# Score masks between the X and T evictions of a chunked RWKV-7 inversion

### What does this kernel compute?

```python
def step(s, inp):
    r_t, w_t, k_t, v_t, kk_t, b_t = inp
    sa = jnp.einsum('bhvk,bhk->bhv', s, kk_t)
    s = (s * w_t[:, :, None, :] - sa[..., None] * b_t[:, :, None, :]
         + v_t[..., None] * k_t[:, :, None, :])
    y = jnp.einsum('bhvk,bhk->bhv', s, r_t)
    return s, y
```

### What does the change do?

On VectorE the masks of the next pair's first cell move from behind the T copy of level 3 to before it, and those of the second cell from behind the T copy of level 4 to before that of level 5. The preparation jobs of places x3 and x5 move behind the T copies: to t3, and to the new place t4 (behind all that follows the T copy of level 4). No operation is added or dropped.

```diff
--- before.py
+++ after.py
@@ -1424,16 +1424,16 @@
                 take_job(name, t, c)
 
 
-        FIRST = {(0, "t1"): ("s00",), (0, "t2"): ("s01",), (0, "x3"): ("h0", "c00"), (0, "x4"): ("c01", "o00", "o01"),
-                 (0, "x5"): ("s10",), (0, "t5"): ("inv", "s11"), (1, "t1"): ("h1", "c10", "c11"), (1, "t2"): ("o10",), (1, "x3"): ("o11", "s20"),
-                 (1, "x4"): ("s21",), (1, "x5"): ("h2", "c20"), (2, "t1"): ("c21", "o20"), (2, "t2"): ("o21",), (2, "x3"): ("u0",),
-                 (2, "x4"): ("n0",), (2, "x5"): ("u1",), (2, "t5"): ("u2",), (3, "t1"): ("k0",), (3, "t2"): ("n1",), (3, "x3"): ("k1",),
-                 (3, "t3"): ("f", "n2"), (3, "x4"): ("k2",)}
-        LATER = {(0, "t5"): ("inv", "s00"), (1, "t1"): ("s01",), (1, "t2"): ("h0", "c00"), (1, "x3"): ("c01", "o00"), (1, "x4"): ("o01", "s10"),
-                 (1, "x5"): ("s11",), (1, "t5"): ("h1", "c10"), (2, "t1"): ("c11", "o10"), (2, "t2"): ("o11",), (2, "x3"): ("s20",),
-                 (2, "x4"): ("s21", "u0"), (2, "x5"): ("h2", "c20", "c21"), (2, "t5"): ("o20", "o21"), (3, "x1"): ("u1",), (3, "t1"): ("n0", "k0"),
-                 (3, "t2"): ("n1",), (3, "x3"): ("k1",), (3, "t3"): ("f", "u2"), (3, "x4"): ("n2", "k2")}
-        SPREAD = {(1, "x5"): (0, 0), (1, "t5"): (0, 1), (2, "x1"): (0, 2), (2, "t1"): (1, 0), (2, "t2"): (1, 1), (2, "x3"): (1, 2),
+        FIRST = {(0, "t1"): ("s00",), (0, "t2"): ("s01",), (0, "t3"): ("h0", "c00"), (0, "x4"): ("c01", "o00", "o01"),
+                 (0, "t4"): ("s10",), (0, "t5"): ("inv", "s11"), (1, "t1"): ("h1", "c10", "c11"), (1, "t2"): ("o10",), (1, "t3"): ("o11", "s20"),
+                 (1, "x4"): ("s21",), (1, "t4"): ("h2", "c20"), (2, "t1"): ("c21", "o20"), (2, "t2"): ("o21",), (2, "t3"): ("u0",),
+                 (2, "x4"): ("n0",), (2, "t4"): ("u1",), (2, "t5"): ("u2",), (3, "t1"): ("k0",), (3, "t2"): ("n1",), (3, "t3"): ("k1", "n2"),
+                 (3, "x4"): ("k2", "f")}
+        LATER = {(0, "t5"): ("inv", "s00"), (1, "t1"): ("s01",), (1, "t2"): ("h0", "c00"), (1, "t3"): ("c01", "o00"), (1, "x4"): ("o01", "s10"),
+                 (1, "t4"): ("s11",), (1, "t5"): ("h1", "c10"), (2, "t1"): ("c11", "o10"), (2, "t2"): ("o11",), (2, "t3"): ("s20",),
+                 (2, "x4"): ("s21", "u0"), (2, "t4"): ("h2", "c20", "c21"), (2, "t5"): ("o20", "o21"), (3, "x1"): ("u1",), (3, "t1"): ("n0", "k0"),
+                 (3, "t2"): ("n1",), (3, "t3"): ("k1", "u2"), (3, "x4"): ("n2",), (3, "t4"): ("k2", "f")}
+        SPREAD = {(1, "t4"): (0, 0), (1, "t5"): (0, 1), (2, "x1"): (0, 2), (2, "t1"): (1, 0), (2, "t2"): (1, 1), (2, "t3"): (1, 2),
                   (3, "x1"): (2, 0), (3, "t1"): (2, 1), (3, "t2"): (2, 2)}
 
         def prepare(t, what):
@@ -1496,6 +1496,8 @@
                         move_state(old[0], 1)
                     if lv == 5:
                         move_state(old[1], 1)
+                if new and lv in (3, 5):
+                    masked(new[lv // 4])
                 between(p, f"x{lv}")
                 take_t(p, lv)
                 if lv == 2 and old:
@@ -1503,14 +1505,10 @@
                 if lv == 3:
                     if old:
                         add_y(old[0])
-                    if new:
-                        masked(new[0])
                 if lv == 4:
                     if old:
                         move_state(old[1], 0)
                     spot(p, 0)
-                    if new:
-                        masked(new[1])
                     spot(p, 1)
                 if lv == 5:
                     spot(p, 2)
```

### What does the profiler show before the change?

The page is one execution under the profiler, slowest core; times in us unless marked ns, Lnnn a source line. Parts: engine busy times, 40 slices in busy tenths (PEclk is TensorE's granted clock), DMA queues, the critical chain, the costliest instruction groups (busy, mean ns, idle before and its releaser), DMA issues.

```text
span 2816.8 us, 70826 instructions
## 1 busy us (share of the span) xinstructions
PE 2573.4 (91%) x30912; PEld 2282.2 (81%) x30912; DVE 1176.9 (42%) x3086; ACT 534.1 (19%) x1289; POOL 530.4 (19%) x553
## 2 busy tenths in 40 slices
PE   6999957887878979759999999999999999999997
PEld 4555526776767735459999999999999999999997
DVE  1598655666776633341332233133223313321313
ACT  4010153453533313300000000000000000000002
POOL 0793005645454410000000000000000000000000
PEclk9999968998999989879999999999999999999999
DMA  6332210000001051178776877777687778768766
GB/s 228 110 106 81 90 43 7 4 8 4 6 3 43 5 193 60 61 269 308 286 269 238 310 274 262 275 285 283 238 311 273 263 260 285 284 251 311 273 255 232
DMA packets 227175, 517.25 MB, mean 184 GB/s; under 512 B 9961, under 2 KB 33769, under 8 KB 226866
## 3 DMA queue, kind: packets, MB, share of 16 engines
q1 hardware_dynamic: 215298, 478.49, 46.0%
q0 software_dynamic: 8064, 21.83, 3.1%
q10 hardware_dynamic: 3632, 14.19, 1.3%
HBM read 488.15 MB, written 26.33 MB: 183 GB/s over the span
## 4 chain that ended last, share of the span: by engine, by line
PE 55%; DVE 1%; DMA 0%; ACT 0%; issue 0%; POOL 0%; ACTq 0%; DVEq 0%; POOLq 0%
PE ps_h L2547 36%; PE ps_ye L2557 17%; PE ps_i L2518 1%; PE ps_te L2525 1%; PE ps_te L2536 0%; DVE wide L2491 0%; DVE after L2401 0%; ACT after L2296 0%; DVE before L2400 0%; DMA prow<-probsT 0%; DMA xp<-h,idx_p 0%; PE ps_i L2519 0%; DVE same L2402 0%; PE ps_i L2526 0%; DVE hot L2411 0%
## 5 line engine op out<-in xcount | busy, mean ns | idle before, releaser
L2547 PE MATMUL ps_h<-xT,w1c 128*128 128x144 f32 x4096 | 546.8, 287 | 1.3 <-ACT xT L2274 1.3
L2547 PE MATMUL ps_h<-xT,w3c 128*128 128x144 f32 x4096 | 543.6, 286 | 0.0
L2547 PEld LDWEIGHTS ps_h<-xT,w1c 128*128 128x128 f32 x4096 | 520.3, 191 | 1.7 <-ACT xT L2274 1.7
L2547 PEld LDWEIGHTS ps_h<-xT,w3c 128*128 128x128 f32 x4096 | 519.1, 190 | 0.0
L2557 PE MATMUL ps_ye<-he,w2c 128*128 128x144 f32 x4096 | 512.1, 286 | 0.0
L2557 PEld LDWEIGHTS ps_ye<-he,w2c 128*128 128x128 f32 x4096 | 505.9, 190 | 0.0
L2461 DVE TENSOR_TENSOR u<-ps_h,sig 128x144 f32<-128x144 f32 x256 | 78.8, 308 | 808.7 <-ACT sig L2308 808.7
L2308 ACT ACTIVATE sig<-ps_h 128x144 f32<-128x144 f32 x256 | 74.2, 290 | 1204.4 <-PE ps_h L2547 1193.9
L577 PE MATMUL front_bank<-wide,win 128*128 128x384 f32 x912 | 299.4, 491 | 2.0 <-DVE wide L460 2.0
L577 PEld LDWEIGHTS front_bank<-wide,win 128*128 128x128 f32 x912 | 174.2, 192 | 129.1 <-issue 6.0
L957 POOL TENSOR_TENSOR lm<-cell,cst 128x256 f32<-128x256 f32 x216 | 161.4, 765 | 359.9 <-DVE cell L1332 246.9
(11 more groups left out here) (307 smaller groups left out, 3000.3 us busy)
## 6 DMA issues: line engine op xcount, KB each, us to landing
w1c<-in_w SPq DMA_DIRECT2D x64, 2048.0 KB, 8.0
w3c<-in_w SPq DMA_DIRECT2D x64, 2048.0 KB, 13.0
w2c<-in_w SPq DMA_DIRECT2D x64, 2048.0 KB, 13.2
ada<-in_ada_w SPq DMA_DIRECT2D x18, 1024.0 KB, 9.5
win<-in_w_in SPq DMA_DIRECT2D x19, 512.0 KB, 4.1
prow<-probsT ACTq DMA_DIRECT2D x16, 576.0 KB, 7.2
z<-in_x_all SPq DMA_DIRECT2D x3, 1536.0 KB, 12.7
acc<-wide SPq DMA_DIRECT2D x9, 512.0 KB, 2.6
```

What stands on the lines that cost most here:

```text
L2547: ins = eng.matmul(ps_h[g % 2][:, off:off + SLOTS], w[:, b, k, f * P:(f + 1) * P], xT[:, k], start=(k == 0), stop=(k == KT - 1))
```

### How long did it take before?

| | |
|---|---|
| median of 3 runs | 2815.94 us (2815.1 to 2818.88) |
| profiled execution | 2818.56 us, span 2816.8 us |
| busy: TensorE, weight loads, VectorE, ScalarE, GpSimd | 91%, 81%, 42%, 19%, 19% |
| the stage of the scan | about 430 to 1000 us of the span |
| X evictions of levels 1 to 5 in the stage | 90, of which 62 waited for TensorE, 72.2 us in all |
| GpSimd's L957 waiting for the masks (L1332) | 14 times, 56.8 us in all |

### What was predicted before the run?

The prediction took the kernel, where the change acts, to be bound by a chain of latencies, not by any engine's work. With 13 us gained and 10 lost, the likeliest time was 2813 us, range 2798 to 2828.

### What happened to the run time?

New time over old: 1.0106, so slower.

The changed kernel takes 2849.0 us in the median of four runs (2841.5 to 2854.3) against 2817.4 us for the kernel before (2815.1 to 2822.5): a ratio of 1.0106, interval 1.0090 to 1.0121. It is slower by about 30 us. Taken again on another chip, where the kernel before took 2816.1 us, it took 2839.6 us: 1.0094, interval 1.0064 to 1.0124.

A forecast was written before the change was run, and what follows sets the result against it.

The forecast's parts named there:

- Step 1: Level 3: masks moved before the T copy no longer hold up level 4's X eviction; some 10 us gained over 17 pairs.
- Step 2: Level 5: masks no longer stand before its X eviction; about 0.2 us gained each, 3 us in all.
- Step 3: Level 5: second cell's masks end later, delaying GpSimd and the next pair; 0.6 us lost on each, 10 us.
- The way to the other side: End of pair: GpSimd's chain sets nearly every start, 17 times 1.5 us against 8 gained, 2833 us; slower by over 0.2%: 0.25.

### Why was the prediction wrong?

The prediction was 2813 us, within 2798 to 2828, with 13 us gained in levels 3 and 4 and 10 us lost in level 5. The kernel took 2849 us.

In what follows a pair of cells is inverted in levels; in each, VectorE takes the first products out of PSUM (the X eviction) and then its half of the second (the T copy). The masks are VectorE's multiplications of the next pair's scores, of which GpSimd cuts what the next pair starts from.

**The main cause** is the place of the second cell's masks. Behind the X eviction of level 5, the last, they end 2.3 us after it has begun. GpSimd then needs two operations of 0.73 us, in order, before TensorE may begin the next pair, 4.0 us after that X eviction began. In the changed kernel 12 of 17 pairs begin within 0.06 us of the end of GpSimd's second operation; before, 4 did. Put back alone, these masks brought the ratio to the kernel before from 1.0106 to 1.0037; moved alone in the kernel before, they cost 0.60% (17 to 19 us); moved a further step back, behind the last T copy, they cost 21 us more. The stretch from this X eviction to the next pair went from 62.0 to 81.8 us over the 17 pairs, of 23.5 us that the stage lost in all.

**Step 1, the gain of 10 us in level 3, failed.** The prediction took the masks of the first cell to hold up the X eviction of level 4, since in one row that eviction began the moment they ended with no wait for TensorE. That is true of the row, but it says only that VectorE came last, not by how much. In a pair without preparation jobs TensorE's products for that eviction ended at 861.41 (start 860.73, 0.68 long), and VectorE began it at 861.62: 0.2 us were to be had, not 0.6 to 1.1. Both cells' other products stand between the T copy and this level in TensorE's queue, and the masks ran in their shadow. The other pairs of the kernel before say the same. By the ends of the products that the trace gives (they are modelled), the X eviction of level 4 began 0.04 to 0.10 us behind them in 12 of the 17 pairs, the pair of the prediction's row among them, and 0.21 to 0.67 us behind in five. Over a usual 0.07 us that is 1.9 us in all, where the prediction had 10. The timelines of VectorE in that pair, kernel before (with TensorE's products for the eviction, from the timeline of all engines) and changed:

```profile
857.15 0.76 DVE L1339 TENSOR_TENSOR xw<-bank,cst 128x256 f32<-128x256 f32 x2 [0.58 <-PE bank L1538]
...
859.42 0.69 DVE L1349 COPY tw<-bank 128x512 f32<-128x512 f32 x1 [1.13 <-PE bank L1538]
...
860.42 1.28 DVE L1332 TENSOR_TENSOR cell<-bank,cst 128x512 f32<-128x512 f32 x2
...
860.73 0.68 PE L1538 MATMUL bank<-tw,lm 64*64 64x64 f32 x32
...
861.62 0.75 DVE L1339 TENSOR_TENSOR xw<-bank,cst 128x256 f32<-128x256 f32 x2
```

```profile
877.15 0.76 DVE L1339 TENSOR_TENSOR xw<-bank,cst 128x256 f32<-128x256 f32 x2 [0.58 <-PE bank L1536]
...
878.60 1.29 DVE L1332 TENSOR_TENSOR cell<-bank,cst 128x512 f32<-128x512 f32 x2 [0.31 <-PE bank L1536]
879.81 0.68 DVE L1349 COPY tw<-bank 128x512 f32<-128x512 f32 x1
...
882.07 0.76 DVE L1339 TENSOR_TENSOR xw<-bank,cst 128x256 f32<-128x256 f32 x2 [1.19 <-PE bank L1536]
```

The masks do not fit their new slot: of the 1.13 us that VectorE had idle, 0.31 pass before the scores are there, and the masks need 1.2 us where 0.8 are left. The T copy comes 2.66 us after the X eviction instead of 2.27; the next X eviction now waits 1.19 us for TensorE, so nothing comes back. Over the 17 pairs the two stretches of level 3 went from 99.8 to 101.6 us: 2 us lost instead of 10 gained. Moved alone, with the preparation left in the same slot, the first masks made the kernel slower by 0.57% (0.37 to 0.78).

**Step 2, 3 us gained before the X eviction of level 5, also failed.** The masks went, but the preparation jobs that had stood behind that eviction (place x5) came to stand there instead: the stretch from the T copy of level 4 to this eviction grew from 68.3 to 72.3 us. The gain itself was there to be had: with the second masks alone moved and no preparation put in their place, the stretch shrank by 7.5 us. That the preparation costs something there is plain from the changed kernel with only the second masks put back: 84.9 us. The prediction counted what moving this preparation freed behind the eviction, and gave no price to where it went.

**Step 3, the loss of 10 us in level 5, had the right mechanism and half the size.** The prediction had 4.1 us from the X eviction of level 5 through masks and GpSimd to the next pair, and 4.0 was measured. In 14 of the 17 pairs the stretch lost 9.6 us together, close to the forecast for all 17. The other three lost 10.2 us: there GpSimd's bonus work (two operations of 0.99 us) stands in its queue behind the two that need the masks, and a TensorE job that waits for it stands ahead of the next pair, so the pair began only 3.5 us after GpSimd had done its part for it. These pairs had no slack before either: TensorE already waited for GpSimd there, 1.89 us in two and 0.96 in the third. In the changed kernel it waited 4.60 us in all three, the granted clock fell to its lower level (0.50) in the wait, and the job behind it took 1.3 us instead of 0.67: 1.9 of the 10.2 us, a term that the prediction did not have. The prediction took a long stretch between the masks and the next pair's products for slack, where in these pairs it was this chain. The Trainium skill says in PSUM — Partial Sum Buffer, "Engine vs sequencer instructions", that the queues of ScalarE, VectorE and GpSimd are strict FIFO. The trace agrees: in these pairs GpSimd had idled for 6.0 to 6.9 us and did the bonus only after the operations that wait for the masks.

**The way to the other side that the prediction named**, GpSimd's chain setting nearly every pair at 1.5 us each against 8 us gained, 2833 us, was the one that came about in the main, without the 8 us: the stretch lost 19.8 us in the trace, where 17 times 1.5 is 25.5.

**What stays open.** Of the 31.6 us between the medians the traces place 22.9; the rest lies in executions of the changed kernel at a lower mean granted clock that have no trace. With the second masks put back, the rest of the change still cost 0.37% (10 us), while its profiled stage is only 1.6 us longer than that of the kernel before, which ran on another chip. The preparation in front of the X eviction of level 5 (16.6 us more in that stretch, 10.6 less behind it) and the later T copy of level 3 (2.3 us) are the likely parts; the preparation tables were not moved alone, so the split between them and the first masks is argued, not shown. Whether the granted clock would have fallen without the longer waits was not tested either.

### What carries over to other kernels?

Before work is moved into an idle slot of one engine, follow its result to every reader: these masks looked cheap on VectorE, and the price was two operations, and in three pairs a queued job, on GpSimd at the one point where little slack was left. An eviction that starts without a wait shows that its engine came last, not by how much; the time to be had is what lies between the end of its products and its start. And moved work needs a price at both ends.

### What did the runs show of the hardware that was not expected?

A longer wait can cost its own length and then some. In the changed kernel and its repeat, and with the second masks ahead of the state update or behind the last T copy, TensorE waited 4.2 to 5.5 us for the bonus in three pairs each; in all 12 cases the granted clock stood at 0.50 when the job began, and the job took 1.3 us. In the kernel before and the two kernels with the second masks at their old place the same wait was 0 to 1.9 us, the clock was at 1.00 in all nine cases, and the job took 0.67 to 0.78 us. It is no certainty: one wait of 4.60 us, with the second masks alone moved, left the clock at 1.00.

One number is worth keeping: from the end of GpSimd's operation to TensorE's product that waits for it, 0.05 to 0.06 us passed in pair after pair. A gap of that size suggests what sets a start, and the waits of the other engines then have to confirm it.
